# A two-layer decoder trunk: the last three quarts of experts in a new order, down matrices loaded by whole rows, the final norm split

**Trace summary.** One profiled execution on the slowest core, in us unless ns is written; L12 is line 12 of the kernel. 1 busy time (PEld: TensorE's weight loads), 2 busy tenths in 40 slices (PEclk: granted clock), 3 DMA queues, 4 the chain that ended last, 5 costly groups with the idle time before them and its releaser, 6 DMA issues.

```text
span 715.4 us, 9565 instructions
## 1 busy us (share of the span) xinstructions
PE 633.6 (89%) x3448; PEld 298.1 (42%) x3449; DVE 190.5 (27%) x732; ACT 171.7 (24%) x450; POOL 11.7 (2%) x22
## 2 busy tenths in 40 slices
PE   7999998999887969798899999999999677699695
PEld 3444565463431414234335566474244133144141
DVE  1312266153101112021024566151221111112113
ACT  2010266262100001011024486263111010001003
POOL 3000000000000000000000200000000000000000
PEclk9999999999978879799799999999999898899899
DMA  9787565347999999999999636550999999999993
GB/s 311 253 341 272 207 226 198 156 163 264 404 413 400 422 400 415 407 402 410 407 385 420 264 127 189 233 207 29 346 398 420 402 411 411 402 407 414 402 401 136
DMA packets 74030, 230.24 MB, mean 322 GB/s; under 512 B 13456, under 2 KB 13456, under 8 KB 59408
## 3 DMA queue, kind: packets, MB, share of 16 engines
q1 hardware_dynamic: 73184, 229.74, 82.9%
q10 hardware_dynamic: 816, 0.11, 0.1%
HBM read 228.78 MB, written 1.05 MB: 321 GB/s over the span
## 4 chain that ended last, share of the span: by engine, by line
PE 58%; SPq 20%; DMA 16%; DVE 3%; ACT 2%; issue 1%; ACTq 0%; DVEq 0%
SPq L374 20%; DMA weights<-in_moe_w_down 13%; PE ps L593 10%; PE ps L874 8%; PE ps L894 8%; PE ps L691 7%; PE ps L860 4%; PE ps L910 3%; DMA weights<-in_moe_w_up 2%; PE ps L640 2%; PE ps L613 2%; PE ps L781 2%; PE ps L639 1%; PE ps L656 1%; PE ps L831 1%
## 5 line engine op out<-in xcount | busy, mean ns | idle before, releaser
L894 PE MATMUL ps<-weights,scr 128*32 128x512 f32 x544 | 89.4, 789 | 61.3 <-DMA weights<-in_moe_w_down 58.4
L874 PE MATMUL ps<-weights,scr 128*32 128x512 f32 x1088 | 120.3, 594 | 1.7 <-DMA weights<-in_moe_w_up 1.7
L593 PE MATMUL ps<-weights,hT 128*128 128x512 f32 x160 | 72.7, 612 | 0.8 <-DVE hT L1231 0.8
L860 PEld LDWEIGHTS ps<-scr,vh 128*128 128x128 f32 x544 | 63.2, 192 | 8.2 <-issue 7.1
L874 PEld LDWEIGHTS ps<-weights,scr 128*32 128x32 f32 x1088 | 33.8, 110 | 74.9 <-issue 73.1
L860 PE MATMUL ps<-scr,vh 128*128 128x128 f32 x544 | 63.7, 275 | 0.8 <-DVE scr L1429 0.8
L910 PE MATMUL ps<-scr 128*128 128x512 f32 x136 | 63.3, 608 | 0.0
L894 PEld LDWEIGHTS ps<-weights,scr 128*32 128x32 f32 x544 | 16.7, 129 | 110.0 <-DMA weights<-in_moe_w_down 68.9
L691 PE MATMUL ps<-weights,hT 128*128 128x512 f32 x128 | 59.3, 594 | 0.0
L1111 ACT ACTIVATE scr<-ps,gcol 128x128 f32<-128x128 f32 x68 | 19.4, 368 | 123.2 <-PE ps L860 123.2
L593 PEld LDWEIGHTS ps<-weights,hT 128*128 128x128 f32 x160 | 30.9, 197 | 37.8 <-issue 36.3
(11 more groups left out here) (217 smaller groups left out, 598.7 us busy)
## 6 DMA issues: line engine op xcount, KB each, us to landing
weights<-in_moe_w_down SPq DMA_DIRECT2D x128, 512.0 KB, 11.7
weights<-in_moe_w_gate SPq DMA_DIRECT2D x56, 1024.0 KB, 14.9
weights<-in_moe_w_up SPq DMA_DIRECT2D x56, 1024.0 KB, 16.8
weights<-in_ev_w_in SPq DMA_DIRECT2D x5, 2048.0 KB, 9.9
weights<-in_moe_w_gate SPq DMA_DIRECT2D x16, 512.0 KB, 10.5
weights<-in_moe_w_up SPq DMA_DIRECT2D x16, 512.0 KB, 11.4
weights<-in_ev_w_out SPq DMA_DIRECT2D x2, 2048.0 KB, 8.2
weights<-in_od_w_out SPq DMA_DIRECT2D x2, 2048.0 KB, 11.6
```

The source lines that it names most:

```text
L593: m = mm(ps[4 + i % 4][:, :], hT[:, c, P * t:P * t + P], w[n % 2][:, c, :], start=(c == 0), stop=(c == C - 1), skip_group_check=True)
L860: m = mm(ps[4 + c // 4][:, P * (c % 4):P * (c % 4) + P], hp[:, t, P * c:P * c + P], pick[:, t].rearrange("p e s -> p (e s)"), start=(t == ...
L874: m = mm(ps[6][SLOTS * e:SLOTS * e + SLOTS, :], xgT[:, c, SLOTS * e:SLOTS * e + SLOTS], w_gu[:, GU_AT[half][e // 2], e % 2, :, c, :], star ...
L894: m = mm(ps[4 + n][SLOTS * e:SLOTS * e + SLOTS, :], hidT[:, c, SLOTS * e:SLOTS * e + SLOTS], w_dn[:, DN_AT, e, c, 512 * n:512 * n + 512], ...
```

**Timings so far.**

- median of 3 runs: 717.16 us
- the profiled execution's own time: 717.1 us
- its span: 715.4 us
- mean granted TensorE clock: 0.943
- PE busy: 633.6 us (89%)
- DVE, ACT busy: 190.5 us (27%), 171.7 us (24%)
- HBM read and written: 228.78 MB, 1.05 MB
- DMA queue q1: 73184 packets, 82.9% of 16 engines' span
- chain that ended last: PE 58%, SyncE's queue 20%, DMA 16%

**Reference program.**

```python
def rms_norm(x, g):
    xf = x.astype(jnp.float32)
    y = xf * lax.rsqrt(jnp.mean(xf * xf, axis=-1, keepdims=True) + NORM_EPS)
    return (y * g.astype(jnp.float32)).astype(x.dtype)
...
    gates = jnp.zeros((N, N_EXPERTS), jnp.float32).at[jnp.arange(N)[:, None], eid].add(w)

    def expert_step(acc, params):
        wg, wu, wd, ge = params
        hh = jax.nn.silu(t @ wg) * (t @ wu)
        return acc + ge[:, None].astype(t.dtype) * (hh @ wd), None
...
    for layer in range(DEPTH):
        ...
        x = x + hier_moe(rms_norm(x, ffn_norm[layer]), moe_w_group[layer], moe_b_group[layer],
                         moe_w_expert[layer], moe_b_expert[layer], moe_w_gate[layer],
                         moe_w_up[layer], moe_w_down[layer])
    return rms_norm(x, final_norm)
```

**Patch.** Five things differ.

- The loads of down matrices of quarts 0 to 6 take whole rows of 1024 numbers (8 KB in memory for each partition), four transfers of 1 MB instead of eight of 512 KB. Those of quart 7 keep their halves and go into place 1.
- The last three quarts of each layer (A: gather, gate and up; B: down and combine) run as A5, A6, B5, A7, B6, B7 instead of A5, B5, A6, B6, A7, B7. ScalarE and VectorE follow the same order.
- The queue loads gate and up of quart 7 whole ahead of the down matrices of quart 6.
- B7 combines its left half before it multiplies by the right half of down.
- In the final norm the left halves are squared before the last right halves are combined, and ScalarE and VectorE each scale a half of every tile; the gain lies in place 3.

The kept hidden values of jobs have twelve slots, in the buffer of hT and of the latents, and eight more in place 0 for quart 7. The diff, without the like loops of ScalarE and VectorE:

```diff
-        hidT_kept = hT[:, :, :].rearrange("p c s -> p (c s)").rearrange("p (r n) -> p r n", r=MAX_ROUNDS)
+        KEPT = 3 * D // (2 * P)
+        hidT_kept = hT_and_lat[:, :].rearrange("p (r n) -> p r n", r=KEPT)
+        last_kept = weights[:, LAST_KEPT_AT, 0:MAX_ROUNDS * 2 * P].rearrange("p (r n) -> p r n", r=MAX_ROUNDS)
...
+        gain = weights[:, 3, 0:D]
...
             def load_down(l, q, parity):
-                for n in range(2):
+                for e in range(LANES):
+                    sp.dma_start(w_dn[:, DN_AT, e].rearrange("p c n -> p (c n)"),
+                                 down_dram[l, q * LANES + e].rearrange("p c n -> p (c n)")
+                                 ).then_inc(dn_loaded[parity], 16)
+
+            def load_last_down(l, q):
+
+                for n, landed in enumerate((dn_loaded[1], dn_last)):
                     for e in range(LANES):
-                        sp.dma_start(w_dn[:, DN_AT, e, :, 512 * n:512 * n + 512],
-                                     down_dram[l, q * LANES + e, :, :, 512 * n:512 * n + 512]
-                                     ).then_inc(dn_loaded[parity][n], 16)
+                        sp.dma_start(w_dn[:, LAST_DN_AT, e, :, 512 * n:512 * n + 512],
+                                     down_dram[l, q * LANES + e, :, :, 512 * n:512 * n + 512]).then_inc(landed, 16)
...
                     before_last = jobs_before(l, q - 1)
                     sp.wait_ge(a_done[l], before_last)
                     load_gu(l, q, 0, q % 2)
+                    load_gu(l, q, 1, q % 2)
                     sp.wait_ge(b_done[l], before_last)
                     load_down(l, q - 1, 1 - q % 2)
-                    load_gu(l, q, 1, q % 2)
-                sp.wait_ge(b_done[l], jobs_before(l, QUARTS - 1))
-                load_down(l, QUARTS - 1, 1)
+                sp.wait_ge(a_done[l], jobs_before(l, QUARTS - 1))
+                load_last_down(l, QUARTS - 1)
...
+            sp.wait_ge(a_done[1], jobs_before(1, QUARTS))
+            sp.dma_start(gain, final_norm.partition_broadcast(P)).then_inc(gain_loaded, 16)
...
+            def down_combine_last(l, gen, job):
+
+                pe.wait_ge(hidT_sb[l], job + 1)
+                pe.wait_ge(dn_loaded[1], gen)
+                down(l, LAST_DN_AT, 0)
+                transpose_pick(l, job)
+                pe.wait_ge(comb_sb[l], job + 1)
+                pe.wait_ge(y_a[l], job + 1)
+                combine(l, 0)
+                pe.wait_ge(dn_last, 16 * 4 * (l + 1))
+                down(l, LAST_DN_AT, 1)
+                pe.wait_ge(y_d[l], job + 1)
+                combine(l, 1)
+
+            def last_quarts(l, gen):
+
+                first5, end5 = jobs_of(pe, l, LAST - 2)
+                with pe.Fori(first5, end5) as job:
+                    gather_gate_up(l, LAST - 2, 1, gen - 16 * 4, job)
+                first6, end6 = jobs_of(pe, l, LAST - 1)
+                with pe.Fori(first6, end6) as job:
+                    gather_gate_up(l, LAST - 1, 0, gen, job)
+                with pe.Fori(first5, end5) as job:
+                    down_combine(l, 1, gen - 16 * 4, job)
+                first7, end7 = jobs_of(pe, l, LAST)
+                with pe.Fori(first7, end7) as job:
+                    gather_gate_up(l, LAST, 1, gen, job)
+                with pe.Fori(first6, end6) as job:
+                    down_combine(l, 0, gen, job)
+                with pe.Fori(first7, end7) as job:
+                    down_combine_last(l, gen, job)
...
-                with pe.Fori(0, QUARTS // 2 - 1) as i:
+                with pe.Fori(0, QUARTS // 2 - 2) as i:
                     quart(l, 2 * i + 1, 1, gen0 + i * GEN)
                     quart(l, 2 * i + 2, 0, gen0 + GEN + i * GEN)
-                quart(l, QUARTS - 1, 1, gen0 + GEN * (QUARTS // 2 - 1))
+                last_quarts(l, gen0 + GEN * (QUARTS // 2 - 1))
...
             def final_squares(jobs):
 
-                for t in range(T):
-                    if t == 1:
-                        act.wait_ge(comb_done[LAYERS - 1], jobs)
-                    for n in range(2):
+                for n in range(2):
+                    for t in range(T):
+                        if n == 1:
+                            act.wait_ge((comb0_done, comb_done)[t][LAYERS - 1], jobs)
                         A(junk_final[2 * t + n], ps[2 * t + n][:, :], ACT.Square, accum_out=ssf[:, t, n:n + 1]
                           ).then_inc(sq_done, 1)
                 for t in range(T):
                     act.wait_ge(rec_ready, 2 * 2 * LAYERS + t + 1)
                     A(rstd[:, t:t + 1], ms[:, t:t + 1], ACT.Sqrt).then_inc(rstd_ready, 1)
-                    if t == 0:
-                        act.wait_ge(gained, 2)
-                        act.wait_ge(rstd_ready, 2 * 2 * LAYERS + 1)
-                        A(xs[:, 0, :], xs[:, 0, :], ACT.Identity, scale=rstd[:, 0:1]).then_inc(y_out[0], 1)
+                    act.wait_ge(gained, t + 1)
+                    act.wait_ge(rstd_ready, 2 * 2 * LAYERS + t + 1)
+                    A(xs[:, t, 0:512], xs[:, t, 0:512], ACT.Identity, scale=rstd[:, t:t + 1]).then_inc(y_out[t], 1)
...
+            def final_norm_out():
+
+                dve.wait_ge(gain_loaded, 16)
+                for t in range(T):
+                    dve.wait_ge(sq_done, t + 1)
+                    V.tensor_tensor(xs[:, t, 0:512], ps[2 * t][:, :], gain[:, 0:512], ALU.mult).then_inc(gained, 1)
+                    link(V.tensor_scalar(ssf[:, t, 0:1], ssf[:, t, 0:1], EPS * D, None, ALU.add))
+                for t in range(T):
+                    dve.wait_ge(sq_done, t + 3)
+                    link(V.tensor_scalar(ms[:, t:t + 1], ssf[:, t, 1:2], ssf[:, t, 0:1], 1.0 / D, ALU.add, ALU.mult))
+                    V.reciprocal(ms[:, t:t + 1], ms[:, t:t + 1]).then_inc(rec_ready, 1)
+                for t in range(T):
+                    dve.wait_ge(rstd_ready, 2 * 2 * LAYERS + t + 1)
+                    V.scalar_tensor_tensor(xs[:, t, 512:D], ps[2 * t + 1][:, :], rstd[:, t:t + 1], gain[:, 512:D],
+                                           ALU.mult, ALU.mult).then_inc(y_out[t], 1)
```

More of the change, by code:

```diff
@@ L84, in trunk @@
         DN_AT = 2
+        LAST_KEPT_AT, LAST_DN_AT = 0, 1
         stream_raw = [weights[:, 3, UNIT // 2 * h:UNIT // 2 * (h + 1)] for h in range(2)]
@@ L96, in trunk @@
         xs = sb("xs", [P, T, D])
-        hT = sb("hT", [P, C, S])
+        hT_and_lat = sb("hT_and_lat", [P, 3 * D])
+        hT = hT_and_lat[:, 0:C * S].rearrange("p (c s) -> p c s", c=C)
         oT = hT
@@ L125, in trunk @@
         lamv = scr[:, 2816:3072].rearrange("p (k n) -> p k n", k=4)
-        gain = sb("gain", [P, D])
-        lat = gain
+        lat = hT_and_lat[:, 2 * D:3 * D]
+        gain = weights[:, 3, 0:D]
         cqT = lat[:, 0:2 * S].rearrange("p (c s) -> p c s", c=2)
@@ L198, in trunk @@
         gub_loaded = [sem("gate_up_23_loaded_even"), sem("gate_up_23_loaded_odd")]
-        dn_loaded = [[sem(f"down_loaded_{x}_{n}") for n in range(2)] for x in ("even", "odd")]
+        dn_loaded = [sem("down_loaded_even"), sem("down_loaded_odd")]
+        dn_last = sem("last_down_right_half")
         gain_loaded, wr_loaded, wr_ready = sem("gain_loaded"), sem("wr_loaded"), sem("wr_ready")
@@ L264, in trunk @@
         y_d = [sem(f"y_dve{i}") for i in L2]
+        comb_left = [sem(f"comb_left_done{i}") for i in L2]
         comb0_done = [sem(f"comb_done_tile0_{i}") for i in L2]
@@ L484, in _ @@
             experts(1)
-            sp.dma_start(gain[:, :], final_norm.partition_broadcast(P)).then_inc(gain_loaded, 16)
+            sp.wait_ge(a_done[1], jobs_before(1, QUARTS))
+            sp.dma_start(gain, final_norm.partition_broadcast(P)).then_inc(gain_loaded, 16)
             for t in range(T):
-                sp.wait_ge(y_out[t], 1)
+                sp.wait_ge(y_out[t], 2)
                 sp.dma_start(out_dram[:, t, :], xs[:, t, :]).then_inc(stored, 16)
@@ L851, in route @@
                    ).then_inc(counts_ready[l], 1)
-            FIRST = 0
+            FIRST, LAST = 0, QUARTS - 1
             def gather_gate_up(l, q, half, gen, job):
@@ L885, in gather_gate_up @@
                 keep_clock(1, 5)
-            def down_combine(l, q, half, gen, job):
-                pe.wait_ge(hidT_sb[l], job + 1)
-                for n in range(2):
[L891 to L900, removed]
-                        for t in range(T):
-                            m = tr(ps[6][:, P * t:P * t + P], pickg[:, t].rearrange("p e s -> p (e s)"),
-                                   ident[:, :])
-                        m.then_inc(cT[l], 1)
-                pe.wait_ge(comb_sb[l], job + 1)
[L907 to L914, removed]
@@ new lines, in down, with combine @@
+            def down(l, at, n):
+                for c in range(FC):
+                    for e in range(LANES):
+                        m = mm(ps[4 + n][SLOTS * e:SLOTS * e + SLOTS, :], hidT[:, c, SLOTS * e:SLOTS * e + SLOTS],
```

(116 more changed lines are left out.)

**Outcome.** New time over old: 0.9846, so faster.

The changed kernel takes 706.63 us (median of four runs, 705.62 to 707.29), the kernel before 717.66 us in the same comparison. The ratio is 0.9846, 95% interval 0.9818 to 0.9875: 11.0 us less. The profiled execution took 706.1 us, its span is 704.4 us.

What follows compares the result with a forecast made beforehand. The prediction took the kernel as bound by transfers of the expert matrices from about 180 to 370 us and 500 to 700 us. Gains of 11 + 2.6 + 2 = 15.6 us, less about 1 us, gave 702.5 us, range 697 to 709.

Steps and rivals of the forecast that it cites:

- the rival: Down loads: their lower rate is not due to piece size; part of the 722 us case, slower by over 0.5%: 0.03.
- The first term: Down loads of quarts 1 to 6, both layers: whole 8 KB rows save 1.0 us a quart, about 11 us.
- The second term: Tail of each layer: gate and up of the last quart ahead of two down loads save 1.3 us a layer, 2.6 us.
- The third term: Final norm: left halves done early and the last scaling split over two engines save about 2 us.
- The 1 us set aside for new code: Code of new loops and waits: about 1 us taken off the summed gain.
- The strongest rival of the forecast: Unrolled loops and later down-place release starve the queue or stall TensorE in the tail: 722 us; slower by over 0.5%: 0.03.

**Why the prediction was right in its direction and main mechanism, and 4 us too low.**

The forecast was 702.5 us from 717.2, in a range of 697 to 709; the kernel takes 706.6 us. It was the faster kernel that was forecast, and for the main reason given, but all three terms of the sum were too large, 11, 2.6 and 2 us against about 8.7, 1.3 and 0.6, and they were added up as if each stood alone, which the first two do not.

**The main cause.** The expert stages are bound by the transfers of the matrices. Down matrices in 2 KB pieces came in at 385 GB/s, in 8 KB pieces they come in at 421, the same as gate and up. The repeat of a quart of four experts fell from 30.72 to 29.85 us. With order and norm left new and only the pieces put back to 2 KB, in transfers of the same 1 MB, the kernel took 716.57 us, which is the time before (ratio 0.9997). So the rival, that the lower rate had nothing to do with the piece size, is refuted. The Trainium skill, "Perfetto Trace Analysis", "DMA Optimizations", says that small transfers put together into larger ones, as from 2 KB to 4 KB or 8 KB, can raise the throughput of a kernel that is bound by DMA. Here the transfers were 512 KB and 1 MB all along; taken of their pieces, the traces agree, with a gain of 9% in rate.

**The first term, 11 us for twelve down loads at 1.0 us: mis-sized, about 8.7 us.** One load gives 30.72 - 29.85 = 0.87 us by the repeats of a quart (the forecast's own 10.9 less 9.9 us, times twelve, would have been 12 us and not 11). And only five loads a layer count. In layer 0 quart 1's down matrices landed 43.6 us after the first gather before and 43.7 us after, so nothing was gained by then; in layer 1 quart 2's landed at 87.4 and then at 86.5 us, 0.9 us for two loads. By the landing of quart 4's the gain is 2.6 us in layer 0 (135.8 to 133.2) and 2.7 us in layer 1 (148.8 to 146.1); two more loads at 0.87 us make 4.3 and 4.4 us, an estimate. The step that failed was to take every quart from 1 to 6 as bound by transfers from its first byte.

**The second term, 1.3 us a layer from the new order of the last quarts: half of it came, and it was the wrong account of what the order is for.** The layers took 5.5 and 4.5 us less; with 4.3 and 4.4 us of faster loads taken off, 1.2 and 0.1 us are left for the tail. The forecast had 25 to 26 us from the landing of quart 7's gate and up to the end; the traces have 27.0 us in both layers (670.4 to 697.4 us in layer 1). The bare products there come to 25.5 us (gate and up 7.07, transposes 2.5, down and combining twice 7.98), so the forecast fits a tail without waits. The missing part lies in quart 7's own down products: left, combine left, right, combine right takes 9.4 us, since TensorE waits twice for a copy out of PSUM (0.52 and 0.81 us), and left, right, combine both takes 7.8 us, as a run with that order shows. That run's layers were no shorter in all (433.6 and 433.7 us), since its gate and up products of quart 7 took 8.77 and 8.39 us instead of 7.07 us.

What the forecast did not see at all is that the order and the rows need each other. By its sum, whole rows alone in the old order should have given 11 us. They gave 3.5 us (713.08 against 716.61 us), because TensorE then waits for all of quart 6's down matrices, computes both halves behind their landing, and everything of quart 7 still follows: 30.6 us from that landing to the end of layer 0 instead of 28.4, and 30.4 instead of 27.7 us in layer 1. So of 4.2 and 3.9 us by which the landings came sooner, 2.2 and 2.7 us were lost. The new order with the split norm, but with 2 KB pieces, gave nothing (716.57 us: layer 0 0.8 us shorter, layer 1 2.0 us longer). Together they give 10 to 11 us. The new order has gate and up of quart 7 already done when quart 6's down matrices land, so only 17.1 us (352.2 to 369.3 us) follow them; with whole rows in both, it makes the layers 3.6 and 3.3 us shorter (213.7 to 210.1, 226.9 to 223.6). That the sum came out near is partly luck: it has no term for this, and it holds only for both changed at once.

**The third term, 2 us from the split norm: mis-sized, 0.6 us.** From the last combining product to the last scaling it was 4.1 us and is 3.5 us; with the old norm put back in the changed kernel it is 4.1 us again. The squares of the left halves, which were to be done early, wait behind ScalarE's wait for the last down product and a table load of 1.28 us, and then stand with the right ones in one row of four.

**The 1 us set aside for new code** does not show: what is ahead of the layers' experts is even 0.7 us shorter, which is of the size by which runs differ. The strongest rival of the forecast, a starved queue and 722 us, did not come: the rate stays near 421 GB/s from quart 3 to the landing of quart 6's down matrices.

**What to carry to other kernels.**

Where a stage is bound by transfers, read the rate by what is in flight, not in the mean: two stretches of one trace, 422 and 385 GB/s, gave the lever and nearly its size. Count only the repeats that wait for a landing. Before terms are added up, ask of each what it gives without the others. A faster load in coarser units moves a wait: look in the tail for what now starts later, since there an order of work that was neutral before may decide whether the gain arrives (3.5 or 10 us here, against the same runs). And what is split in order to run early pays only if nothing on its engine, such as a table load, stands ahead of it.

**What the runs showed of the hardware that was not expected.**

**Pieces, not transfers, set the rate, and the step lies between 2 and 4 KB.** Four transfers of 1 MB in 2 KB pieces ran at 387 GB/s, the eight of 512 KB before at 385. In 505 to 510 us of the changed kernel, where quart 2's halves of gate and up are in flight in 4 KB pieces and transfers of 512 KB, the rate is 419, about that of 8 KB pieces; it is one stretch of one trace. The Trainium skill, "DMA: Bandwidth & Descriptors", "Rules for kernel authors", asks for transfers of 1 MiB or more for the best bandwidth. Here four transfers of that size (1024 KB) moved 387 or 421 GB/s by their pieces, and 512 KB in 4 KB pieces moved 419, so it was the pieces that made the difference. How long SyncE is held goes with the pieces too. To issue the 4.19 MB of a down load of layer 1 it took 7.9 to 18.6 us before, 6.6 to 15.0 us in 2 KB pieces with four transfers, and about 1.75 us each time in the changed kernel, but there 16.9 us for quart 7's, in eight transfers of 2 KB pieces. One load each of the kernel before, of the changed kernel and of that with four transfers in 2 KB pieces:

```profile
600.11 18.60 SPq L374 DMA_DIRECT2D weights<-in_moe_w_down  x8
```

```profile
661.66 1.75 SPq L379 DMA_DIRECT2D weights<-in_moe_w_down  x4
```

```profile
668.97 10.21 SPq L380 DMA_DIRECT2D weights<-in_moe_w_down  x4
```

This did not slow the transfers: in 606 to 616 us of the kernel before, while SyncE was issuing, they ran at 422 GB/s.

**A short wait more can cost a clock level.** Gate and up products of quart 7 are the same 64 matmuls in all runs. In the runs with the new order they stand behind a wait for their matrices. After waits of 1.43, 1.47, 1.59 and 2.07 us they took 7.07 us, at a granted clock of 1.00 (2.4 GHz). After 2.23 us they took 8.77 us, after 2.72 us 8.77, after 3.79 us 8.39 and after 4.04 us 8.76, each with a stretch of granted clock 0.50 (1.2 GHz) in it, though TensorE had been busy at 1.00 up to the wait. Two of them, from layer 0 of the changed kernel with 2 KB pieces and of that with both halves of quart 7's down computed before either is combined:

```profile
346.26 7.07 PE L888 MATMUL ps<-weights,scr 128*32 128x512 f32 x64 [2.07 <-DMA weights<-in_moe_w_up]
```

```profile
341.57 8.77 PE L887 MATMUL ps<-weights,scr 128*32 128x512 f32 x64 [2.72 <-DMA weights<-in_moe_w_up]
```

So a kernel whose TensorE is a little earlier at the same landing can end no sooner: in layer 1 the run with this order of quart 7's down products reached the wait 2 us sooner and began quart 6's down products 1.3 us later (681.5 us, not 680.25).
